# Holding x on chip between its load and the residual, and beginning the second stage with the last two tiles

## The diff under test

x of a tile stays in its buffer from its one load until `wo` has been added; there are twelve x buffers (0 to 11), six of them in the SBUF of w_ff1's slots, three w_ada slots in place of four, and a ring for dynamic DMA of 8,192 bytes in place of the default. Tile 0 is scaled into a buffer of its own (`xn`). Stage B takes tiles in the order 6, 7, 0, 1, 2, 3, 4, 5, the first two from their buffers. Gate 1 is spread over the partitions by matmuls against the identity. The output projections stand elsewhere in A (MID, LATE), that of tile 6 still behind `u` of tile 7. The load of x tile 2 no longer waits for the first transposes; the loads of w_ada, w_in and w_ff1 are issued in other places.

```diff
-BASE = 16512
+RING = 8192
+BASE = RING + 128
-ADA_SLOT = {2: 0, 3: 1, 0: 2, 1: 3, 4: 0, 5: 1, 6: 2, 7: 3, 8: 0, 9: 1, 10: 2, 11: 3}
+ADA_SLOT = {2: 0, 3: 1, 0: 2, 1: 0, 4: 1, 5: 2, 6: 0, 7: 1, 8: 2, 9: 0, 10: 1, 11: 2}
-A_X = (0, 2, 0, 2, 0, 0, 0, 0)
-A_XR = (4, 2, 4, 2, 4, 2, 2, 2)
+A_X = (0, 2, 4, 6, 8, 10, 0, 2)
+B_TILE = (6, 7, 0, 1, 2, 3, 4, 5)
-MID = {4: 1, 5: 3, 6: 5, 7: 6}
-LATE = {3: 0, 4: 2, 5: 4}
+MID = {3: 0, 4: 2, 5: 4, 6: 5, 7: 6}
+LATE = {3: 1, 4: 3}
...
             if (i, n) == (3, 1):
-                mod_row(2)
+                spread_cols(4)
+                spread_cols(5)
...
             if i in MID:
                 out_projection(MID[i])
             extra(i, 3)
-            if i + 1 == NT:
-                b_transposes(0, 0)
-            elif ("A", i + 1) not in BY_DMA:
+            if i + 1 < NT:
                 a_transposes(i + 1, 0)
             ch(i, 0)
             ch(i, 1)
             b(i, 0)
-            if i + 1 == NT:
-                b_transposes(0, 1)
-            elif ("A", i + 1) not in BY_DMA:
+            if i + 1 < NT:
                 a_transposes(i + 1, 1)
             extra(i, 4)
             ch(i, 2)
             b(i, 1)
             ch(i, 3)
             b(i, 2)
+            if i + 1 == NT:
+                b_transposes(0, 0)
+                b_transposes(0, 1)
             spatial(i, 0)
             spatial(i, 1)
             b(i, 3)
...
         def b_squares(i, j):
-            act.wait_ge(x_in[b_x(i) + j], ("B", i))
...
+            if i < 2:
+                act.wait_ge(x1_done, (B_TILE[i], j, 1))
             else:
+                act.wait_ge(x_in[b_x(i) + j], ("B", i))
...
-            eng.activation(out=X[j], in_=X[j], func=AF.Copy, scale=a_stat(0, j)[2]).then_inc(*x_scaled.up(j))
+            eng.activation(out=xn[j], in_=X[j], func=AF.Copy, scale=a_stat(0, j)[2]).then_inc(*x_scaled.up(j))
...
-                    dve.wait_ge(modB_in, 2)
+                    dve.wait_ge(g1_done, 5)
...
             ch(i, 3)
             b(i, 2)
+            if i + 1 == NT:
+                b_normed(0, 0)
+                b_normed(0, 1)
             gated(i, 0)
             gated(i, 1)
             b(i, 3)
...
-                    pool.wait_ge(x_in[A_XR[i] + j], ("again", i))
...
         ada(0)
-        ada(1)
         eng.memset(mhalf, -0.5).then_inc(*made.up("mhalf"))
         ident(identb, "identb")
-        for nm in "vChB":
-            load_win(nm)
...
         row_rs("A", 0, 0)
         row_rs("A", 0, 1)
+        ada(1)
+        for nm in "vChB":
+            load_win(nm)
...
         def load_a(i, j):
             b = A_X[i] + j
-            if i == 2:
-                sp.wait_ge(ps_x, 3)
-            elif i > 2:
-                sp.wait_ge(hb_done, ("A", {3: 1, 4: 2, 5: 4, 6: 5, 7: 6}[i], j))
+            if i == 4:
+                sp.wait_ge(ps_set, "scw")
+                sp.wait_ge(bsK_in, 0)
+            elif i > 5:
+                sp.wait_ge(x1_out[b], i - 6)
...
-        def reload(i, j):
-            b = A_XR[i] + j
...
-                store_row(2)
-                spread_row(2, gt1B)
...
-                load_b(0, 0)
-                load_b(0, 1)
```

More of the change, by code:

```diff
@@ L96 @@
 S_FF2 = {3: 0, 8: 1, 13: 2, 18: 3}
-BY_DMA = [("B", i) for i in range(2, NT)]
+BY_DMA = tuple(range(2, NT))
 def b_x(i):
@@ L158, in write_program @@
     place[0] = slot[0] + 65536
-    ada_w = [at("ada%d" % i, slot[i], 4096, BF16).rearrange("p (k n) -> p k n", k=8) for i in range(4)]
+    ada_w = [at("ada%d" % i, slot[i], 4096, BF16).rearrange("p (k n) -> p k n", k=8) for i in range(3)]
     wff1 = [at("wff1_%d" % i, slot[i], 4096, BF16).rearrange("p (k n) -> p k n", k=8) for i in range(8)]
-    X45 = [at("X%d" % (4 + i), slot[4] + 4096 * i, D, F32) for i in range(2)]
-    u2T = at("u2T", slot[4], 4 * TILE, BF16)
+    X4to9 = [at("X%d" % (4 + i), slot[(4, 4, 6, 6, 7, 7)[i]] + i % 2 * 4096, D, F32) for i in range(6)]
     hT2 = at("hT2", slot[5], 8 * TILE, BF16)
@@ L165, in write_program @@
     acc2 = [at("acc%d" % (2 + i), slot[5] + 6144 + 1024 * i, TILE, F32) for i in range(2)]
-    aT += [at("aT%d" % (2 + i), slot[6] + 2048 * i, 4 * TILE, BF16) for i in range(2)]
-    bT3 = at("bT3", slot[6] + 4096, 4 * TILE, BF16)
+    aT += [at("aT%d" % (2 + i), slot[3] + 2048 * i, 4 * TILE, BF16) for i in range(2)]
+    bT3 = at("bT3", slot[3] + 4096, 4 * TILE, BF16)
+    u2T = at("u2T", slot[3] + 6144, 4 * TILE, BF16)
     bsrow = at("bsrow", slot[7], 512, F32)
@@ L177, in write_program @@
     sqv, sqv_off = take("sqv", DA, F32)
-    vn, _ = many("vn", 2, DA, BF16)
+    vn, vn_off = many("vn", 2, DA, BF16)
+    xn = [at("xn%d" % i, vn_off + 4096 * i, D, F32) for i in range(2)]
     uT, _ = many("uT", 2, 4 * TILE, BF16)
@@ L191, in write_program @@
     X, _ = many("X", 4, D, F32)
-    X += X45
+    X += X4to9
+    X += [take("X%d" % (10 + i), D, F32)[0] for i in range(2)]
     tmpA, tmpA_off = take("tmpA", D, F32)
@@ L227, in write_program @@
     swB = at("swB", sw_off + 512, 128, F32)
-    xout, _ = take("xout", 128, F32)
+    xout, xout_off = take("xout", 128, F32)
+    xS, scS = at("xS", xout_off, 128, F32), at("scS", sw_off + 512, 128, F32)
     cS, cP = vgs[0][:, 0:128], vgs[1][0:8, 0:128]
@@ L232, in write_program @@
     col = at("col", aT_off, 512, F32)
-    col4 = col.rearrange("p (c t) -> p c t", c=4)
+    cols = [col, at("col2", bT_off, 512, F32)]
+    col4 = [t.rearrange("p (c t) -> p c t", c=4) for t in cols]
     hst = sw[4][:, 0:8]
@@ L297, in write_program @@
     st88_in = [flag("st88_in%d" % i) for i in range(6)]
-    x_in = [flag("x_in%d" % b) for b in range(6)]
-    ada_in = [flag("ada_in%d" % s) for s in range(4)]
+    x_in = [flag("x_in%d" % b) for b in range(12)]
+    ada_in = [flag("ada_in%d" % s) for s in range(3)]
     win_in = {nm: flag("win_in_" + nm) for nm in "uvBCh"}
@@ L307, in write_program @@
     modrow_out, modB_in = flag("modrow_out"), flag("modB_in")
-    x1_out = [flag("x1_out%d" % b) for b in range(6)]
+    x1_out = [flag("x1_out%d" % b) for b in range(12)]
     y_out = [flag("y_out%d" % b) for b in range(4)]
@@ L373, in first_transposes, with spread_cols @@
                         k = 2 * n + kk
-                        ins = eng.transpose(ps[:, kk * TILE + j * 128:kk * TILE + (j + 1) * 128], X[j][:, k * 128:(k + 1) * 128], identf)
+                        ins = eng.transpose(ps[:, kk * TILE + j * 128:kk * TILE + (j + 1) * 128], xn[j][:, k * 128:(k + 1) * 128], identf)
                 ins.then_inc(*ps_x.up(n))
-        def ada_rows_of_g1(q):
+        def spread_cols(q):
             ps, before = banks.take(g1_done, q)
@@ L382, in ada_rows_of_g1 @@
             for c in range(4):
-                ins = eng.matmul(ps[:, c * 128:(c + 1) * 128], lhsT=col4[:, c, :], rhs=identf, start=True, stop=True)
+                ins = eng.matmul(ps[:, c * 128:(c + 1) * 128], lhsT=col4[q == 5][:, c, :], rhs=identf, start=True, stop=True)
             ins.then_inc(*ps_col.up(q))
@@ L410, in h_landed @@
                     pe.wait_ge(hT_dve if n % 2 else hT_act, ("x", n))
-            elif ("A", i) in BY_DMA:
-                for j in range(2):
-                    pe.wait_ge(turned_in[j], ("A", i))
             else:
@@ L664, in ff1 @@
             pe.wait_ge(ff1_in[p], 0)
-            if ("B", i) in BY_DMA:
+            if i in BY_DMA:
                 for j in range(2):
-                    pe.wait_ge(turned_in[j], ("B", i))
+                    pe.wait_ge(turned_in[j], i)
             else:
@@ L716, in tensor_program @@
         ada_cols(3)
-        ada_rows_of_g1(2)
-        ada_rows_of_g1(3)
+        spread_cols(2)
+        spread_cols(3)
         u_held(0)
@@ L777, in tensor_program @@
             extra(i, 1)
+            if i in EARLY:
+                out_projection(EARLY[i])
             for c in range(4):
@@ L847, in b_squares @@
         def b_squares(i, j):
-            act.wait_ge(x_in[b_x(i) + j], ("B", i))
-            before = ("B", i - 1) if i else ("A", 7)
-            if before in BY_DMA:
-                act.wait_ge(turned_in[j], before)
-            else:
-                act.wait_ge(ps_tr, before + (j,))
+            if i < 2:
+                act.wait_ge(x1_done, (B_TILE[i], j, 1))
+            else:
+                act.wait_ge(x_in[b_x(i) + j], ("B", i))
+            if i - 1 in BY_DMA:
+                act.wait_ge(turned_in[j], i - 1)
+            else:
+                act.wait_ge(ps_tr, ("B", i - 1, j) if i else ("A", 7, j))
             eng.activation(out=hb[j], in_=X[b_x(i) + j], func=AF.Square, accum_out=b_stat(i, j)[0]).then_inc(*sq_done.up(("B", i, j)))
@@ L867, in first_h, with spread_rows @@
                 ins.then_inc(*hT_act.up(("x", 2 * hf) if kk else ("x half", hf)))
-        def g1_rows(q):
+        def spread_rows(q):
+            dst = g1B if q < 4 else gt1B
             act.wait_ge(ps_col, q)
-            eng.activation(out=g1B[:, q % 2 * 512:q % 2 * 512 + 512], in_=home["col", q], func=AF.Copy).then_inc(*g1_done.up(q))
```

(176 more changed lines are left out.)

39 lines of the change are left out of this document (8 added, 31 removed).

## The program it belongs to

```python
h = rmsnorm(x, g_mix) * (1.0 + sc1) + sh1
u, v, bg, cg, hin = split(h @ w_in)          # five parts of 512 columns
a_out = gelu(u) * (W_s norm(gelu(v)) + b_s)  # W_s: lower triangle, per chunk of 128 tokens
b_out = bg * conv3(cg * hin)                 # causal, width 3
x = x + gt1 * (concat(a_out, b_out) @ w_out)
h2 = rmsnorm(x, g_ffn) * (1.0 + sc2) + sh2
x = x + gt2 * (square(relu(h2 @ w_ff1)) @ w_ff2)
y = rmsnorm(x, g_final)
```

## The kernel as it stood

| | |
|---|---|
| time, median of 3 runs | 768.03 us (767.24 to 768.29) |
| profiled execution, its own time | 765.63 us |
| its span, slowest core | 764.1 us (cores 760.6 to 764.1) |
| granted TensorE clock, mean per core | 0.978 to 0.991 |
| busy: PE, DVE, ACT, POOL | 713.7, 372.2, 260.5, 143.9 us |
| DMA queue 0 (issued by POOL) | 36.70 MB, 34.6% of 16 engines' span |
| DMA queue 1 (issued by SP) | 48.41 MB, 20.6% |
| chain that ended last | PE 83%, DMA 4%, DVE 4%, issue 3%, ACT 3%, POOL 1% |

### Its profile

One profiled execution on the slowest core, in us unless ns is written; L12 is line 12 of the kernel. 1 busy time (PEld: TensorE's weight loads), 2 busy tenths in 40 slices (PEclk: granted clock), 3 DMA queues, 4 the chain that ended last, 5 costly groups with the idle time before them and its releaser, 6 DMA issues.

```text
span 764.1 us, 15949 instructions; the slowest of 8 cores (760.6 to 764.1 us)
## 1 busy us (share of the span) xinstructions
PE 713.7 (93%) x5752; PEld 490.8 (64%) x5752; DVE 372.2 (49%) x803; ACT 260.5 (34%) x560; POOL 143.9 (19%) x154
## 2 busy tenths in 40 slices
PE   1479899999999999999999999999999999999996
PEld 0455577757575766854874874864865865855854
DVE  0332767676767576531544534533543533534523
ACT  3333335423232332531440440440530531521611
POOL 5321402453635453110020000000000000000000
PEclk9788999999999999999999999999999999999999
DMA  8999999999999969992301201201201201211001
GB/s 161 204 154 159 196 183 153 189 228 252 200 254 197 217 132 216 217 192 42 113 1 56 87 3 55 83 2 55 84 1 56 84 15 42 84 15 41 30 1 55
DMA packets 59650, 86.12 MB, mean 113 GB/s; under 512 B 14876, under 2 KB 44326, under 8 KB 59574
## 3 DMA queue, kind: packets, MB, share of 16 engines
q0 software_dynamic: 32304, 36.70, 34.6%
q1 hardware_dynamic: 27270, 48.41, 20.6%
HBM read 101.73 MB, written 16.96 MB: 155 GB/s over the span
## 4 chain that ended last, share of the span: by engine, by line
PE 83%; DMA 4%; DVE 4%; issue 3%; ACT 3%; POOL 1%; DVEq 0%; another core or an unknown queue 0%; ACTq 0%; POOLq 0%
PE ps L673 29%; PE ps L681 25%; PE ps L424 11%; PE ps L519 7%; DMA win_u<-w_in 4%; PE ps L705 4%; PE ps L449 2%; DVE acc L1080 1%; ACT hb L845 1%; PE ps L619 1%; PE ps L362 1%; DVE hb L1080 1%; POOL stat L1692 1%; PE ps L394 1%; ACT Cs L933 1%
## 5 line engine op out<-in xcount | busy, mean ns | idle before, releaser
L673 PE MATMUL ps<-hT,wff 128*128 128x256 bf16 (+1 forms) x2048 | 228.7, 273 | 1.7 <-DVE tmpy L1077 1.7
L673 PEld LDWEIGHTS ps<-hT,wff 128*128 128x128 bf16 x2048 | 199.8, 98 | 29.4 <-issue 2.2
L681 PE MATMUL ps<-wff,f1T 128*128 128x512 bf16 (+1 forms) x928 | 194.6, 372 | 0.0
L1692 POOL TENSOR_TENSOR stat<-stat,mhalf 128x1 f32<-128x1 f32 (+1 forms) x64 | 57.6, 899 | 546.5 <-DVE stat L1083 546.2
L681 PEld LDWEIGHTS ps<-wff,f1T 128*128 128x128 bf16 x928 | 90.8, 98 | 101.4
L953 ACT ACTIVATE rr<-ps,bF 128x256 f32<-128x256 f32 x256 | 117.6, 473 | 112.1 <-PE ps L673 74.1
L1077 DVE TENSOR_TENSOR f1T<-rr 128x256 bf16<-128x256 f32 x256 | 106.8, 426 | 79.7 <-ACT rr L953 78.8
L1077 DVE TENSOR_TENSOR tmpy<-ps,gt1B 128x512 f32<-128x512 f32 (+1 forms) x33 | 22.3, 675 | 129.3 <-PE ps L681 109.6
L964 ACT ACTIVATE tmpA<-X 128x1024 f32<-128x1024 f32 x14 | 14.8, 1058 | 153.3 <-DVE X L1077 153.3
L1715 POOL TENSOR_TENSOR X<-tmpx,X 128x512 f32<-128x512 f32 x32 | 42.6, 1352 | 28.6 <-DMA X<-x_p 25.5
L1080 DVE SCALAR_TENSOR_TENSOR hb<-X,stat,g1B 128x1024 bf16<-128x1024 f32 x30 | 42.0, 1417 | 1.6 <-POOL stat L1692 1.6
(11 more groups left out here) (188 smaller groups left out, 617.6 us busy)
## 6 DMA issues: line engine op xcount, KB each, us to landing
X<-x_p SPq DMA_DIRECT2D x32, 512.0 KB, 12.0
wff<-w_ff POOLq DMA_DIRECT2D x16, 1024.0 KB, 32.4
ada<-w_ada POOLq DMA_DIRECT2D x12, 1024.0 KB, 41.8
x_scr<-X SPq DMA_DIRECT2D x16, 512.0 KB, 9.0
X<-x_scr SPq DMA_DIRECT2D x16, 512.0 KB, 5.1
y_p<-X SPq DMA_DIRECT2D x14, 512.0 KB, 2.9
wout<-w_out POOLq DMA_DIRECT2D x2, 1024.0 KB, 85.4
win_u<-w_in POOLq DMA_DIRECT2D x1, 1024.0 KB, 34.2
```

Of the source, the lines that this page charges most:

```text
L673: ins = eng.matmul(ps[:, 0:w], lhsT=wff1[p][:, k, o:o + 128], rhs=h[:, k, 0:w], start=(k == 0), stop=(k == 7))
L681: ins = eng.matmul(ps[:, 0:w], lhsT=f1T[:, k, rows(j)], rhs=wff2[:, k, lo:lo + w], start=(k == 0), stop=(k == 31))
L1692: return eng.tensor_tensor(out=out, in0=in_, in1=mhalf[:, 0:n], op=ALU.pow)
```

## Measured

Run time went up by 1.0%.

The changed kernel is slower by 1.0%: 1.0100 times the kernel before, 95% interval 1.0062 to 1.0139. Its runs took 773.78 and 776.64 us, beside 767.63 us (median of 4) for the kernel before; two further runs, in which the cores of one die showed a lower clock, are left out, though the plain median of 803.64 us counts them. The profiled execution took 773.78 us, with a span of 772.0 us on its slowest core.

A forecast was written before the change was run, and what follows sets the result against it. The prediction took TensorE as the limit from about 140 us to the end. It added 3.7 us for spreading gate 1 and 3.8 us for the A-to-B handover to 768.0, giving 775.5 us, range 770 to 780.

The forecast's parts named there:

- the start, put at nothing: Start of the kernel: it does not change much, as the software queue carries the same weights in the same order.
- the handover costs 3.8 us: Start of stage B: TensorE waits 3.9 us for tile 6's norms, 0.4 filled by first transposes, some tenths added; 3.8 us.
- The forecast of the hole: Before B's second transpose: TensorE leaves the third B product at 290.93, the norms end no sooner than 294.8; 3.9 us.
- the order, not tile 6 itself: B's first tile: squares, means and norms come behind tile 6's output projection in tile 7, transposes after the third B product.
- the spread costs 2.05 us a group, 3.7 in all: Gate 1: two groups of four fp32 matmuls, 2.05 us each, 4.1 us, less one small transpose; about 3.7 us added.
- win_u, the weights of u, lands near its old time: Start: win_u lands near its old time, though tile 2, wst and gvB are issued earlier ahead of it.
- the hidden wait, put on the other side only: Stage A: earlier output projections and the spread hide waits of 2.4 and 1.8 us; counted only in the faster case.
- the other side: Whole kernel: win_u's 4.9 us wait goes, waits of 2.4 and 1.8 us and the norms hide; 762.6 us; faster 0.13.
- removed transfers are not on the path: From about 140 us to the end: the removed second load of x and two loads of x1 are not on the path.

## Afterwards

### Why the time came out as forecast, and why the sum behind it was not right

The forecast was 775.5 us (770 to 780); 1.0100 times 767.63 us is 775.3 us. Direction and main mechanism held. That the size held was luck: the terms were off and their errors cancelled. Against the sum the handover cost 3.4 us more and the spread of gate 1 1.2 us less; the start, put at nothing, cost 1.4 us, a hidden wait, also put at nothing, gave back 3.3 us, and all other stretches together gave back 0.5 us (mean of the eight cores).

**The main cause is the handover from stage A to stage B.** Stage B begins with a tile whose squares and norms stand late in ScalarE's and VectorE's orders, with its transposes ahead of other work in TensorE's. The stretch from tile 7's first v product to its output projection grew from 31.30 to 38.48 us, +7.2 us, and the whole span by 7.3 us. With squares, norms and transposes back at their old places (fed from another tile's finished x1) it took 31.30 us again, and the kernel 1.0023 times the kernel before.

**Step: the handover costs 3.8 us. Mis-sized, it cost 7.2.** The forecast of the hole, in which TensorE stands idle ahead of the transposes of B's first tile, was good: 3.9 us from the last product's end to the second transposes, less the first; the trace has waits of 3.59 and 0.54 us, 4.1 in all. What failed is that the sum ended there. Behind the hole the granted clock is 0.53 for 6 us and 0.87 for the next 4.7, and the last B product takes 1.89 us where it takes 1.05 at the full clock. With the hole filled by products that nobody reads the clock stayed at 1.00 and 2.7 us came back, though the wait for the norms stayed; so some 4.5 us are the waiting itself. The Trainium skill, "TensorE: Matmul & The Clock Gate", section "What's actually happening", says that the gate's resting state is the throttled one and activity releases it; the trace agrees, 1.00 up to the gap and 0.53 behind it. The sum had also left out that the first feed-forward product needs the transposes copied: with the squares, means and norms moved sooner the hole fell to 0.28 us, but only 4.3 us came back, as a wait of 1.28 us for that copy and one of 0.76 us for a bank of TensorE's results showed up.

**Step: the order, not tile 6 itself. Right in substance.** The forecast said that squares, means and norms "come behind" the projection of tile 6. It is their places in the orders that made the hole: tile 6's x1 was complete 2.44 us before its squares began, and with squares, means and norms moved sooner, x1 no sooner, the waits of 3.59 and 0.54 us fell to one of 0.28 us. A run with that projection before u of tile 7 changed nothing, but tells little, since x1 came only 0.8 us sooner in it. Nor is it shown that the other 2.9 us of the handover can be had with tile 6: at the old places the norms read tile 5's x1, since tile 6's would not have been there in time.

**Step: the spread costs 2.05 us a group, 3.7 in all. Mis-sized, 2.5.** (The two groups less the 0.28 us of the transpose that goes are 3.8, not 3.7.) The row came from a stretch at the low clock, as the windows view of the kernel before shows:

```profile
25.00:40.00 15.00, 5.91 (x53) 5.07 (x54) 6.30 (x14) 4.11 (x8) 4.77 (x5) 0.58 1.08 198
```

In tile 3 the clock is full (1.00 from 133 to 137 us). With the groups run twice, four of them passed in 3.67 us, 0.92 each; the rest of the 2.5 us is the wait for the second group's columns and issue.

**Step: win_u, the weights of u, lands near its old time. Wrong, and worth little.** Its first product started 5.5 us later (43.33 against 37.87 us, mean of the cores). With the load of x tile 2, and those of w_s and g_v behind it, made to wait as before, it started at 37.64. The Trainium skill, "DMA: Bandwidth & Descriptors", section "Queues, rings and completion order", has each DMA engine take turns between queues by packets; the runs fit this, in that loads on one queue moved the product that waits for the other queue's by 5.7 us, but do not show the turns themselves. Yet only 1.4 us of it remained at the first v product (1.3 to 2.2 us in the six profiled kernels with this start), and undoing it left the mean span at 769.80 us against 769.84. With u sooner TensorE waited 2.9 us more for pieces of w_ada before the first v product and worked 2.6 us longer at a lower clock (0.85 against 0.98), so that 0.6 us was left there, which the later stretches used up.

**Step: the hidden wait, put on the other side only. It happened.** The forecast named the earlier projections hiding a wait of 1.8 us as part of how it could fail, and left it out of the sum. It gave back 3.3 us. PE's timeline of the kernel before, and the window behind the wait:

```profile
138.89 0.46 PE L565 MATMUL ps<-swA,ones 128*128 128x128 f32 x2 [1.83 <-DVE swA L1077]
...
139.63 1.59 PE L424 MATMUL ps<-hT,win_C 128*128 128x256 bf16 x8
```

```profile
139.00:145.00 6.00, 6.00 (x44) 4.80 (x45) 3.52 (x9) 2.37 (x4) 4.52 (x3) 0.72 1.07 251
```

The wait of 1.83 us was followed by 6 us at a clock of 0.72, with C products of 1.59 us where 1.04 is usual. Six of the eight cores show this. On the other two the same wait was followed by a clock of 1.00, and the stretch from the first u product of tile 3 to the first v product of tile 4 took 27.1 us, not 28.8: the slow products cost 1.7 us where they came. In the changed kernel the output projection of tile 0 stands ahead of these sums, no wait is seen there, and the granted clock is 1.00 (137 to 150 us):

```profile
148.21 0.39 PE L566 MATMUL ps<-swA,ones 128*128 128x128 f32 x2
...
148.88 1.04 PE L425 MATMUL ps<-hT,win_C 128*128 128x256 bf16 x8
```

This share was read from the traces alone; no run put the projection of tile 0 back.

**Step: removed transfers are not on the path. Right.** The hardware queue moved 12 MB less (48.41 to 36.35 MB), and from the output projection of tile 7 to the end the two kernels differ by 0.06 us, from the first v product to that of tile 3 by 0.00.

### What to carry to other kernels

Where TensorE is busy from end to end, a transfer saved off its path may be worth nothing, as here, and a wait put on the path can cost more than its length: count the slow products behind a hole too (here 2.7 us beside a hole of some 4). When a first tile is handed from one stage to the next, look for the places of its squares, norms, transposes and copies in every engine's order, not only for when its data is ready. Take a price from a row only with the granted clock of that stretch beside it.

### What the runs showed of the hardware that was not expected

Behind the same short waits the clock fell on some cores and not on others. With the norms moved sooner, PE waited 0.28, 0.76 and 1.28 us on every core. On the slowest the window behind reads:

```profile
297.00:302.60 5.60, 5.50 (x33) 4.00 (x35) 2.78 (x9) 1.64 (x6) 0.06 (x1) 0.71 1.03 165
```

The stretch from the first feed-forward product to the output projection of tile 7 took 5.5 us there, and 3.8 to 4.0 us on the other seven cores, whose clock was 1.00 behind the same waits. In the kernel before, one wait of 1.83 us was followed by a clock of 0.72 on six cores and of 1.00 on two. What decides it, no run shows.

With the ring of 8,192 bytes GpSimd stood still while issuing: it waited 10.06 us in front of the load of win_h, until the second piece of w_ada had landed at 31.0 us. Before the change it issued the loads of win_v, win_C, win_h and win_B one behind the other at 7.9 to 10.6 us. The row of the changed kernel:

```profile
31.35 0.89 POOL L1663 DMA_DIRECT2D win_h<-w_in  x1 [10.06 <-issue]
```

That the ring's size is the reason was not tried by itself.
